# Sample attention in four units with a running maximum, each step holding one prompt block

## The edit

The sample attention is cut in four units, each four sequences by eight pages, two units for each group of sequences. The second unit of a pair rescales the first one's context and sum by the difference of their running maxima. A unit has four steps; each of the sixteen steps also holds one prompt block, all of whose PSUM tiles lie in one bank. A slab now holds two sequences by eight pages. Slabs of unit 2 come free with unit 0's value sum, those of unit 3 with unit 1's. SyncE issues all latents and unit 0's keys, GpSimd the other keys. The keys of two pages are turned together. The residual x returns to SBUF after the attention.

```diff
+UNIT_SLABS = ((0, 3), (1, 2), (4, 7), (5, 6))
...
-        slab_free |= {CACHE0 + n: (sa_ctx, 1 + n // 4) for n in range(NS)}
+        slab_free |= {CACHE0 + n: (sa_ctx, unit + 1) for unit in range(4) for n in UNIT_SLABS[unit]}
...
+            def load_unit(unit):
+                for y in range(2):
+                    wait_free(CACHE0 + UNIT_SLABS[unit][y])
+                    load_latents(sp, unit, y)
+            load_keys(sp, 0)
+            load_unit(0)
+            load_unit(1)
...
+            load_unit(2)
+            load_unit(3)
...
-            for u in range(RING):
+            for u in (0, 3, 1, 2):
                 wait_free(OUT0 + u)
                 sp.dma_start(slab[(OUT0 + u) % RING], w_out[:, :, u * SLAB_COLS:(u + 1) * SLAB_COLS]).then_inc(slab_in[(OUT0 + u) % RING], 16)
+                if u == 3:
+                    sp.wait_ge(sa_ctxT, 2)
+                    sp.dma_start(x_home[:, :], x_park).then_inc(x_back, 16)
...
+            load_keys(pool, 1)
+            pool.wait_ge(sa_tr, 5 * 3 + 1)
+            load_keys(pool, 2)
+            pool.wait_ge(sa_tr, 5 * 7 + 1)
+            load_keys(pool, 3)
...
-                    for q in ACT_PAGES:
-                        load_latents(act, q)
...
+            for m in range(16):
+                if m < 15:
+                    lat_copy(m + 1, 0)
+                    lat_copy(m + 1, 1)
+                exponential(m)
+                if m < 15:
+                    lat_copy(m + 1, 2)
+                block_turned(m)
+                if m and m % 4 == 0:
+                    unit_exp(m // 4 - 1)
+                if m < 15:
+                    lat_copy(m + 1, 3)
+                if m and m % 4 == 0:
+                    unit_turned(m // 4 - 1)
...
+            def key_turn(m):
+                unit, kb = m // 4, m % 4
+                if kb == 0:
+                    pe.wait_ge(kr_in[unit], 16 * 32)
...
+            def lat_turn(m, q):
+                unit, kb = m // 4, m % 4
+                if kb == 0 and q % 2 == 0:
+                    n = CACHE0 + UNIT_SLABS[unit][q // 2]
+                    pe.wait_ge(slab_in[n % RING], slab_ready(n))
...
+            key_turn(0)
+            for q in range(4):
+                lat_turn(0, q)
+            pe.wait_ge(ql_ready, 2 * MH)
+            for m in range(16):
+                if m < 15:
+                    key_turn(m + 1)
+                block_scores(m)
+                if m >= 5 and m % 4 == 1:
+                    unit_values(m // 4 - 1)
+                if m < 15:
+                    for q in range(3):
+                        lat_turn(m + 1, q)
+                if m == 0:
+                    pe.wait_ge(qs_ready, 1)
+                key_scores(m)
+                block_turn(m)
+                if m < 15:
+                    lat_turn(m + 1, 3)
+                block_values(m)
+                if m and m % 4 == 0:
+                    unit_turn(m // 4 - 1)
+                if m == 10:
+                    ctx_turn(0)
+            unit_turn(3)
+            unit_values(3)
+            ctx_turn(1)
...
+            for m in range(16):
+                if m < 15:
+                    key_copy(m + 1)
+                mask_and_max(m)
+                if m >= 5 and m % 4 == 1:
+                    unit_out(m // 4 - 1)
+                normalize(m)
+                score_copy(m)
+                if m % 4 == 3:
+                    unit_max(m // 4)
+                block_out(m)
+                if m and m % 4 == 0:
+                    unit_turned(m // 4 - 1)
+                if m == 10:
+                    ctx_out(0)
```

More of the change, by code:

```diff
@@ L325, in build, with stat @@
         rot_b, o = carve(o, NTOK)
[L327 to L333, removed]
+        S, o = carve(0, 2, 8 * P + 32)
+        latS, o = carve(o, 2, 4, 512)
+        krS, o = carve(o, 2, 4 * P)
+        pT, o = carve(o, 9, P)
         qs, o = carve(o, 2, NS * 32)
-        qrs = S2.rearrange("p a b -> p (a b)")[:, 0:NS * 32]
-        ctxs = pT2[:, 0, :]
+        sm, o = carve(o, 32)
         assert o <= MLA_END
-        kr_pages, _ = carve(KR_PAGES, 4, NPAGES * ROPE)
+        MAX0, SUM0, AGE, TOTAL, INV, PEAK = 4, 8, 12, 13, 14, 15
+        def stat(n):
+            return sm[:, n:n + 1]
+        kr_odd, _ = carve(KR_PAGES, 4, 8 * ROPE)
+        kr_pages = [x_home[:, 0:32 * ROPE].rearrange("p (q c) -> p q c", q=4), kr_odd]
+        S2, pT2 = (x_home[:, c:c + 512].rearrange("p (a b) -> p a b", a=2) for c in (2048, 2560))
+        qrs, ctx_old, ctxs = (x_home[:, c:c + 256] for c in (3072, 3328, 3584))
         osq, _ = carve(15840, 2, NTOK)
@@ L441, in wait, with load_pages, load_keys, load_latents @@
                 eng.sem_inc(passed[eng.engine], 1)
-        ACT_PAGES = (5, 7)
-        def load_pages(eng, q, src, dst, done):
-            with eng.Fori(0, NPAGES // 4) as g:
+        def load_pages(eng, src, unit, q, dst, done):
+            first_page = (4 * (unit // 2) + q) * NPAGES + unit % 2 * 8
+            with eng.Fori(0, 2) as g:
                 _, pages = nc.values_load_multi_w_load_instructions(
-                    page_ids[0:1, bass.ds(g * 4 + q * NPAGES, 4)], engines=[eng.engine], min_val=0, max_val=src.shape[1] - 1)
+                    page_ids[0:1, bass.ds(g * 4 + first_page, 4)], engines=[eng.engine], min_val=0, max_val=src.shape[1] - 1)
                 for e, page in enumerate(pages):
                     eng.dma_start(dst(g * 4 + e), src[0][bass.ds(page, 1), :, :].rearrange("o p c -> (o p) c")).then_inc(done, 16)
[L453 to L460, removed]
+        def load_keys(eng, unit):
+            for q in range(4):
+                load_pages(eng, a["cache_krope"], unit, q, lambda g: kr_pages[unit % 2][:, q, bass.ds(g * ROPE, ROPE)], kr_in[unit])
+        def load_latents(eng, unit, y):
+            s = (CACHE0 + UNIT_SLABS[unit][y]) % RING
+            for x in range(2):
+                load_pages(eng, a["cache_latent"], unit, 2 * y + x,
+                           lambda g: slab[s][:, bass.ds(g + 8 * x, 1), :].rearrange("p o c -> p (o c)"), slab_in[s])
         block = ctx.enter_context(nc.Block())
@@ L579, in _ @@
                          a["mla_w_uk"][0].rearrange("(k p) h n -> p k (h n)", p=P)).then_inc(slab_in[s], 16)
+            sp.wait_ge(state_out, 16 * 9 * PAIRS)
             sp.dma_start(w_uv, a["mla_w_uv"][0].rearrange("(k p) h n -> p k (h n)", p=P)).then_inc(uv_in, 16)
             sp.wait_ge(ids_in, 16)
[L583 to L598, removed]
+            sp.wait_ge(pe_pair, PAIRS * PE_N)
+            def load_unit(unit):
[5 more added lines that the diff above has]
+            load_unit(1)
+            sp.wait_ge(lat_rows, 4)
+            for t in range(2):
+                rows = slice(t * P, (t + 1) * P)
+                sp.dma_start(a["new_latent_prompt"][0, 0, rows, :], latN[:, t, :]).then_inc(stored, 16)
+                sp.dma_start(a["new_krope_prompt"][0, 0, rows, :], krN[:, 64 * t:64 * t + 64]).then_inc(stored, 16)
+            sp.dma_start(a["new_latent_sample"][0].rearrange("s t c -> (s t) c"), latN[0:32, 2, :]).then_inc(stored, 16)
+            sp.dma_start(a["new_krope_sample"][0].rearrange("s t c -> (s t) c"), krN[0:32, 128:192]).then_inc(stored, 16)
+            load_unit(2)
+            load_unit(3)
             w_out = a["w_out"][0].rearrange("(k p) c -> p k c", p=P)
@@ L747, in _ @@
             for r in range(2):
[L748 to L753, removed]
-            ins.then_inc(qs_ready, 1)
+                ch.mark(pool.tensor_copy(qs[:, r, :].rearrange("p (q h t) -> p q h t", q=NS, h=MH),
+                                         qlT[:, r, :, NP_TOK:NTOK].rearrange("p h (q t) -> p q h t", t=TS)))
+            ch.wait()
+            for e in range(2):
+                ins = pool.tensor_copy(qrs[64 * e:64 * e + 64, :].rearrange("p (q h t) -> p q h t", q=NS, h=MH),
+                                       qrT[0:64, :, NP_TOK:NTOK].rearrange("p h (q t) -> p q h t", t=TS))
+                if e == 0:
+                    ch.link(ins)
+            ins.then_inc(qs_ready, 1)
+            pool.wait_ge(ids_in, 16)
+            pool.wait_ge(ql_mm, MH)
+            load_keys(pool, 1)
[3 more added lines that the diff above has]
+            load_keys(pool, 3)
             pool.wait_ge(x_back, 16)
@@ L1044, in exponential, with block_turned @@
                                accum_out=sm[:, 2 + n % 2:3 + n % 2]).then_inc(pa_exp, 1)
-            exponential(0)
-            for n in range(2 * MH):
+            def block_turned(n):
                 nk = (n % 2 + 1) * P
-                if n + 1 < 2 * MH:
-                    exponential(n + 1)
                 act.wait_ge(pa_T, n + 1)
@@ new lines, in block_turned, with lat_copy, unit_exp @@
+                act.activation(pT2[:, n % 2, 0:nk], bank[7][:, 0:nk], ACT.Copy).then_inc(pa_pT, 1)
+            def lat_copy(m, q):
+                act.wait_ge(sa_tr, 5 * m + 2 + q)
+                if m >= 2:
+                    act.wait_ge(sa_s, m - 1)
```

(213 more changed lines are left out.)

85 lines of the change are left out of this document (11 added, 74 removed).

## What the kernel has to compute

```python
def _latent_attend(q_lat, q_rope, lat, kr, q_pos, k_pos):
    scale = (MLA_NOPE + MLA_ROPE) ** -0.5
    latf = lat.astype(F32)
    s = (jnp.einsum('qhr,kr->hqk', q_lat.astype(F32), latf)
         + jnp.einsum('qhd,kd->hqk', q_rope.astype(F32), kr.astype(F32))) * scale
    s = jnp.where(k_pos[None, None, :] <= q_pos[None, :, None], s, -jnp.inf)
    p = jax.nn.softmax(s, axis=-1)
    return jnp.einsum('hqk,kr->qhr', p, latf)
# prompt: query blocks of 128, latents of the 256 prompt rows (rank 256, rotary key 64)
# sample: per sequence, lat = concat(cache_latent[pages], new rows), kr likewise
```

## The kernel as it stood

| | |
|---|---|
| time, median of 3 (lowest, highest) | 2011.71 us (2010.65, 2033.93) |
| profiled execution: time, span | 2014.94 us, 2012.9 us |
| busy PE / DVE / ACT / POOL | 1786.6 / 1145.9 / 294.3 / 355.2 us |
| last chain: PE, DMA, DVE, issue | 81%, 7%, 5%, 3% of the span |
| stretch 736 to 790 us | PE busy 49.53 us, granted clock 0.50 |
| stretch 818 to 868 us | PE busy 38.19 us, granted clock 0.94 |
| stretch 886 to 921 us | PE busy 3.49 us, granted clock 0.54, DMA share 0.87 |
| stretch 921 to 969 us | PE busy 36.65 us, granted clock 0.91 |

### Its profile

How to read it: one execution, slowest core, us unless ns; L and a number is a source line. 1 busy time by engine, 2 the same in 40 slices (tenths; PEclk the granted TensorE clock), 3 DMA queues, 4 the chain that set the end, 5 groups by cost and what they waited for, 6 DMA issues and landing times.

```text
span 2012.9 us, 38753 instructions
## 1 busy us (share of the span) xinstructions
PE 1786.6 (89%) x15648; PEld 1567.6 (78%) x15648; DVE 1145.9 (57%) x1619; ACT 294.3 (15%) x707; POOL 355.2 (18%) x527
## 2 busy tenths in 40 slices
PE   4879999999999698645789599999999999999995
PEld 2369998667766455434589499999999999999995
DVE  1157775534542453312377877666766676667676
ACT  0030002422221231212200410000000000000003
POOL 0001000333331244331001521001100110011113
PEclk7789999988988786877999699999999999999997
DMA  9986553955665414042345245555555455555521
GB/s 329 358 262 216 169 166 132 337 202 172 230 223 209 165 48 125 4 127 83 120 142 162 80 126 168 168 168 168 168 164 158 150 162 164 168 168 168 168 84 48
DMA packets 284006, 333.48 MB, mean 166 GB/s; under 512 B 29875, under 2 KB 229076, under 8 KB 283156
## 3 DMA queue, kind: packets, MB, share of 16 engines
q1 hardware_dynamic: 274722, 319.55, 48.5%
q10 hardware_dynamic: 5548, 8.01, 1.2%
q0 software_dynamic: 3584, 3.68, 0.6%
HBM read 323.63 MB, written 7.57 MB: 165 GB/s over the span
## 4 chain that ended last, share of the span: by engine, by line
PE 81%; DMA 7%; DVE 5%; issue 3%; ACT 2%; SPq 2%; POOL 0%; ACTq 0%; DVEq 0%
PE bank L1215 19%; PE bank L1217 19%; PE bank L1216 19%; DMA slab<-in_w_ada_dram 5%; PE bank L1273 3%; PE bank L1468 2%; PE bank L1682 2%; PE bank L1660 1%; DVE xT L2265 1%; PE bank L1700 1%; PE bank L1455 1%; PE bank L1600 1%; PE bank L1174 1%; PE bank L1596 1%; PE bank L1740 1%
## 5 line engine op out<-in xcount | busy, mean ns | idle before, releaser
L1215 PE MATMUL bank<-arena_hi 128*128 128x288 f32 (+1 forms) x2864 | 855.2, 299 | 41.1 <-DVE hT_lo L1848 27.9
L1217 PE MATMUL bank<-arena_hi,slab_lo 128*128 128x288 f32 (+1 forms) x2864 | 845.4, 295 | 0.0
L1215 PEld LDWEIGHTS bank<-arena_hi 128*128 128x128 f32 (+1 forms) x2864 | 539.1, 188 | 49.8 <-DVE hT_lo L1848 25.9
L1216 PE MATMUL bank<-hT_lo,arena_hi 128*128 128x288 f32 (+2 forms) x1840 | 546.2, 297 | 0.0
L1217 PEld LDWEIGHTS bank<-arena_hi,slab_lo 128*128 128x128 f32 (+1 forms) x2864 | 542.0, 189 | 0.0
L2205 DVE TENSOR_TENSOR slab_lo<-slab,arena_hi 128x2048 fp32r<-128x2048 f32 x144 | 352.1, 2445 | 5.0
L1216 PEld LDWEIGHTS bank<-hT_lo,arena_hi 128*128 128x128 f32 (+2 forms) x1840 | 348.7, 190 | 0.1
L2204 DVE CAST arena_hi<-slab 128x2048 fp32r<-128x2048 f32 x144 | 176.9, 1228 | 281.9 <-PE bank L1217 274.5
L1216 PE MATMUL bank<-arena_hi 128*128 128x288 f32 x1024 | 302.1, 295 | 0.0
L1216 PEld LDWEIGHTS bank<-arena_hi 128*128 128x128 f32 x1024 | 192.3, 188 | 0.0
L787 POOL TENSOR_TENSOR arena<-arena 128x288 f32<-128x288 f32 x64 | 68.3, 1068 | 649.1 <-ACT arena L1120 649.1
(11 more groups left out here) (357 smaller groups left out, 1937.7 us busy)
## 6 DMA issues: line engine op xcount, KB each, us to landing
slab<-in_w_ada_dram SPq DMA_DIRECT2D x48, 2048.0 KB, 8.9
slab<-in_w_up_dram SPq DMA_DIRECT2D x32, 2048.0 KB, 9.2
slab<-in_w_down_dram SPq DMA_DIRECT2D x32, 2048.0 KB, 8.6
slab<-in_w_in_dram SPq DMA_DIRECT2D x16, 2048.0 KB, 8.5
slab<-in_w_out_dram SPq DMA_DIRECT2D x8, 2048.0 KB, 9.1
slab<-in_cache_latent_dram SPq DMA_DIRECT2D x96, 128.0 KB, 2.6
slab<-in_cache_latent_dram ACTq DMA_DIRECT2D x32, 128.0 KB, 3.4
arena<-in_cache_krope_dram POOLq DMA_DIRECT2D x112, 32.0 KB, 2.3
```

The costliest lines, as they stand in the source:

```text
L1215: pe.matmul(b[0:w, 0:NTOK], w_hi[:, k, 0:w], x_hi[:, k, :], start=(k == 0), stop=False)
L1216: pe.matmul(b[0:w, 0:NTOK], w_hi[:, k, 0:w], x_lo[:, k, :], start=False, stop=False)
L1217: mm = pe.matmul(b[0:w, 0:NTOK], w_lo[:, k, 0:w], x_hi[:, k, :], start=False, stop=(k == KT - 1))
```

## Forecast, written ahead of the run

TensorE's order and page-transfer waits were taken to bound the stretch from prompt blocks through sample attention. Ending at 940 us, some 45 earlier, plus 6 from the w_out slab, about 51 saved: 1961 us, range 1938 to 1985.

## Timing with the edit

The kernel now needs 2.9% less time.

The changed kernel took 1960.97 us (median of four, 1952.53 to 1969.88) against 2015.88 us before on the same chip: 0.9713 of the time, 95% interval 0.9635 to 0.979. The profiled execution took 1958.84 us, its span is 1957.2 us.

The account below looks back on a forecast made before the run.

Parts of the forecast that it names:

- A merged step of 8 to 8.5 us: Sample attention step holding one prompt block: about 4.4 us sample work plus 3 to 3.5 block work; sixteen take 135 us.
- The length of the stretch: Prompt blocks and sample attention on TensorE: steps start at 740 us, the end comes at 940, some 45 earlier.
- early steps slow by the key loads or by the clock: First merged steps: slowed by GpSimd's key loads or the clock, within the first value sum at about 800 us.
- Two waits of about 19 us for the latents of units 2 and 3: TensorE before steps 7 and 11: each time about 34 us of SyncE's loading meets some 15 us of work.
- The legs of the sum: Attention: first value sum at about 800, 54 us to the second, 34 to unit 3's latents, 52 to the end.
- 6 us from the early w_out slab: After the attention: first w_out slab comes during unit 3, saving another 6 us of the chain's 8.84 us wait.
- The rival at 1985: Merged steps: in-order waits stretch them to 10 us, or TensorE starts at half clock; no gain over 2%; same 0.29.

## Review

### Why the prediction was right

The forecast was 1961 us, and the kernel took 1960.97 against 2015.88 before (0.9713, 0.9635 to 0.979). The main cause is that TensorE's work and short waits in the attention fell from 220.6 to 147.3 us. Two parts of the change, each worth about half of the gain in time, brought this, and longer waits for pages, 52.1 us instead of 31.5, were a brake.

- **All but the merging, about half of the gain.** With the units (four sequences by eight pages each) kept but the prompt blocks put back ahead of them, two in flight as before, the kernel took 1991.93 us, 0.9854 of before. The largest item in its trace is the sample step: with two buffers for turned latents and keys it took 4.18 us without a gap, instead of 5.83 with 1.42 idle, 26 us in sixteen steps. Longer waits for pages took 17.6 us of that back (49.1 instead of 31.5); shorter softmax waits (3.7 us instead of 10.2) and an earlier w_uk brought some more. No run takes these items apart, the second buffers among them.
- **The blocks inside the steps, the other half.** From 1991.93 to 1960.97. A step with a block took 7.0 to 7.4 us, so a block costs about 3 us there; apart, the sixteen took 77 us in the old kernel.
- **The brake: 52.1 us of waiting for pages, 31.5 before.** With units 2 and 3 loaded by four transfers each, from fixed pages, instead of 32, their wait fell from 37.4 to 2.0 us and the time to 1926.38; with unit 1 loaded so too it was 1905.27. The bytes and the release of the slabs were the same: it is issuing page by page through the table that costs. Those waits, with the lower clock behind them, hold back about as much as the change gained.

Point by point:

- **A merged step of 8 to 8.5 us:** mis-sized. 7.0 to 7.4 measured. The forecast's own terms, 4.4 us of sample work and 3 to 3.5 of block work, add up to 7.4 to 7.9, and measured they were 4.18 and about 3.
- **The length of the stretch:** 200 us forecast (740 to 940), 199.4 measured (735.05 to 934.43). That it fits so well is partly luck. Sixteen steps at 7.2 us are 115 us, where the forecast took 135. What took these 20 us back is a wait of 14.24 us for unit 1's keys, which GpSimd issued from 736.81 to about 771 us, and some 6 us more; the work right behind each wait ran at less than the full clock. The forecast allowed for early steps slow by the key loads or by the clock, without a price of its own.
- **Two waits of about 19 us for the latents of units 2 and 3:** right: 18.78 and 18.61, for the reason given. SyncE's 64 issues and the wait between took 86.66 us. The rate of before (31.12 us for 32 pages) carried over.
- **The legs of the sum:** the first value sum was said at about 800 and ended at 795.7; the two later legs, 54 and 34 us, measured 55.5 (795.7 to 851.2) and 34.9 (851.2 to 886.1), the last 48 instead of 52. The sum's end, 940, is 48 us ahead of the old 988 and not "some 45"; carried through, it gives 1958.
- **6 us from the early w_out slab:** 4. The 8.84 us wait for the slab is gone, but VectorE then had the norm still to do.
- **The rival at 1985 (steps of 10 us, or half clock early):** did not come. The first steps took 7.0 and 7.4 us at a granted clock of 1.00.
- **Missed:** moving the return of x behind the attention halved the landing of w_uk ahead of it, 10.74 to 5.27 us.

Is the gain the clock? Prompt blocks apart ran long at half clock (0.52 granted over 83 us), merged steps at full clock except behind a wait. Extra products in the blocks' gaps held the clock at 0.99 to 1.00. In the kernel with the blocks ahead of the units that took the median from 1991.93 to 1983.39 us, and more of these products to 1978.51. As shares of before these are 0.9854, 0.9826 and 0.9802, and the intervals overlap. So by the medians 9 to 13 of the 31 us that merging brought are the clock's, which is not clear of noise, and 18 to 22 are not; by the traces alone the clock's part would be larger (24 us in the block stretch). Its share stays open. In the old kernel the same products gave nothing (0.9986, 0.996 to 1.0012), although its blocks took 58.3 us instead of 76.9: TensorE then stood 14.37 us, instead of 4.24, for GpSimd's copies of the sample queries, which stood behind 64 key issues. So the clock by itself was worth nothing there.

That different issuers help only by their own issue time is what the Trainium skill's page DMA: Bandwidth & Descriptors (Issuing engines are not separate DMA queues) states; it calls that time usually small beside the transfer. Here it was not: a 128 KB page took SyncE 0.97 us to issue (31.12 us for 32), and taking 28 of 32 issues away removed the wait. In the kernel before, SyncE and ScalarE issued the second group's pages side by side and 282 GB/s came in; with SyncE alone, in the changed kernel, 153, and with whole transfers 293.

### What to carry to other kernels

Where pages are fetched one by one, count issues per queue before bytes: the time from a buffer's release to its next use must hold all issues on that queue. Merging two chains of dependent work pays when each fills the other's waits, but first look whether a second buffer takes those waits away more cheaply; here the kernel with second buffers and units, but no merging, had half of the gain. A stretch made faster gives nothing where another engine's queue ends the same stretch.

### What was not expected of the hardware

With gaps of 0.37 and 0.47 us in nearly every block TensorE ran mostly at 1.2 GHz (granted 0.52 over 83.4 us of blocks); with extra products in those gaps it stayed at 2.4 GHz (0.99 over 62.9 us). The Trainium skill's page TensorE: Matmul & The Clock Gate (A second HAM failure mode: psum-queue depth-cycling) says of one measured kernel that short idles between groups of products made the clock fall and rise again. The blocks of the kernel before agree in part: their clock rose and fell (0.50 to 790 us, 1.00 from 790 to 805, then 0.59 to 813.6), but the gaps were no smaller at the full clock (0.37, 0.47 and 0.89 us) than at half (0.37 and 0.47). The sample steps of before, too, held the full clock (1.00 from 824.7 to 867 us) with a gap of 1.42 us in each, so gaps of this size do not settle the clock by themselves.
